# Chunkwise gated recurrence: differences of mids summed by TensorE, key products for two heads at once, masking after the turn, the last weight block rounded ahead of the silus

### Which function is being tuned?

```python
CHUNK = 16
def step(S, inp):
    qc, kc, vc, lc = inp
    b = jnp.cumsum(lc, axis=1)
    b_mid = b[:, CHUNK // 2 - 1:CHUNK // 2]
    qi = qc * jnp.exp(b - b_mid)
    ki = kc * jnp.exp(b_mid - b)
    A = jnp.einsum('bthd,bshd->bhts', qi, ki)
    A = jnp.where(mask, A, 0.0)
    o = jnp.einsum('bhts,bshv->bthv', A, vc) + jnp.einsum('bthd,bhdv->bthv', qc * jnp.exp(b), S)
    b_last = b[:, -1:]
    S = jnp.exp(b_last[:, 0])[..., None] * S + jnp.einsum('bshd,bshv->bhdv', kc * jnp.exp(b_last - b), vc)
    return S, o
...
o_f, s_f = gla_chunked(q, k[:, :, 0], i, log_f[:, :, 0], s0[:, 0])
o_b, s_b = gla_chunked(flip(q), flip(k[:, :, 1]), flip(i), flip(log_f[:, :, 1]), s0[:, 1])
o = rmsnorm(o_f + flip(o_b), o_norm) * jax.nn.silu(g)
out = o.reshape(B, T, D_MODEL) @ w_o
```

### What does the change do?

The triangular constants are followed by 48 more columns per direction (`steps`), so that `front`'s product gives the differences of the chunks' middle sums, already clamped to the sign needed, for the pairs of chunks that are used. ScalarE takes their exponential straight out of PSUM; VectorE's `differences` are gone. The key products take two heads in one instruction. The scores are copied out of PSUM unmasked by ScalarE, turned, and masked by VectorE as they are taken out of PSUM after the turn, 256 columns at a time. ScalarE rounds the halves of block 11 before the last two silus. The store that clears rows in memory reads `attn` for its zeros.

```diff
-                for h in range(HQ): ...
-                    mm(bank[h // 2][:, (P + NCH) * (h % 2):(P + NCH) * (h % 2 + 1)], l_tok[:, g, cols],
-                       cst[:, lo:lo + P + NCH], True, True)
+                    mm(bank[h // 2][:, SUMS * (h % 2):SUMS * (h % 2 + 1)], l_tok[:, g, cols], cst[:, lo:lo + SUMS], True, True)
...
             for j in range(4):
                 act.wait_ge(g_ready, j + 1)
                 if j == 2:
+                    for h in range(2):
+                        round_mixer(11, h)
                     act.wait_ge(g_ready, 4)
                 act.activation(sgT[j // 2][:, 2 * (j % 2):2 * (j % 2) + 2, :], bank[4 + j]..., ACT.Silu).then_inc(g_taken, 1)
-                round_mixer(10 + j // 2, j % 2)
+                if j < 2:
+                    round_mixer(10, j)
...
-                act.copy(pairs(gm[:, now, :], NCH), sums4[:, :, :, P:P + NCH]).then_inc(gm_done, 1)
...
+                act.activation(pairs(decay[:, now, :], STEPS), sums4[:, :, :, P + NCH:], ACT.Exp).then_inc(decay_done, 1)
...
-            def decays(b):
-                act.wait_ge(diff_done, b + 1)
-                act.activation(decay[:, b % 2, :], decay[:, b % 2, :], ACT.Exp).then_inc(decay_done, 1)
+            def take_scores(b):
+                for pair in range(2):
+                    act.wait_ge(ko_used, 2 * b + pair + 1)
+                    if b >= 2:
+                        act.wait_ge(at_turned, 2 * (b - 2) + pair + 1)
+                    act.copy(raw_scores[:, b % 2, 2 * pair:2 * pair + 2, :],
+                             bank[4 + pair].rearrange("p (a b) -> p a b", a=2)).then_inc(at_done, 1)
...
             for b in range(8):
                 if b < 7:
                     exponentials(b + 1)
-                    decays(b + 1)
+                take_scores(b)
                 if b:
                     take_outputs(b - 1)
                 if b == 7:
                     out_deviation(0)
                     out_deviation(1)
-                for pair in range(2):
-                    act.wait_ge(at_turned, 2 * b + pair + 1)
-                    if b >= 2:
-                        act.wait_ge(ro_done, b - 1)
-                    act.copy(attn[:, b % 2, 2 * P * pair:2 * P * (pair + 1)].rearrange("p (a b) -> p a b", b=CHUNK),
-                             bank[4 + pair].rearrange("p (a b) -> p a b", b=32)[:, :, 0:CHUNK]).then_inc(at_taken, 1)
...
+            def keys_out(b, pair):
+                n = b % 2
+                dve.wait_ge(decay_done, b + 1)
+                dve.wait_ge(kin_done, b + 1)
+                if b:
+                    dve.wait_ge(ko_used, 2 * (b - 1) + pair + 1)
+                hs = slice(2 * pair, 2 * pair + 2)
...
+                for half in range(2):
...
+                    last = dve.tensor_tensor(k_out[:, hs, :]...[:, :, cs, js, :], k_in[:, b % 2, :]...,
+                                             steps..., ALU.mult)
+                last.then_inc(ko_ready, 1)
+
+            def masked(b):
+                n = b % 2
+                mask = con("mask_" + "fb"[n]).bitcast(U32).rearrange("p (a b) -> p a b", b=CHUNK)
                 for pair in range(2):
+                    dve.wait_ge(at_turned, 2 * b + pair + 1)
                     if b >= 2:
+                        dve.wait_ge(ro_done, b - 1)
+                    dve.copy_predicated(attn[:, n, 2 * P * pair:2 * P * (pair + 1)]...,
+                                        mask.unsqueeze(1).broadcast_to([P, 2, NCH, CHUNK]),
+                                        bank[4 + pair]...[:, :, :, 0:CHUNK]).then_inc(at_taken, 1)
+
+            scaled(0)
+            keys_out(0, 0)
+            keys_out(0, 1)
+            dve.wait_ge(late_cleared, 16 * (NE + 1))
+            for b in range(8):
                 if b < 7:
                     scaled(b + 1)
+                    keys_out(b + 1, 0)
+                masked(b)
+                if b < 7:
+                    keys_out(b + 1, 1)
```

More of the change, by code:

```diff
@@ L50 @@
 SLOTS = 2 * P
+STEPS = 3 * NCH * NCH // 4
+SUMS = P + NCH + STEPS
 _CONST = {}
 _at = 0
-for _name, _n in (("ident", P), ("within_f", P), ("mids_f", NCH), ("within_b", P), ("mids_b", NCH),
-                  ("to_end_f", P), ("to_end_b", P), ("mask_f", 2 * P), ("mask_b", 2 * P), ("pick", 12),
+for _name, _n in (("ident", P), ("within_f", P), ("mids_f", NCH), ("steps_f", STEPS),
+                  ("within_b", P), ("mids_b", NCH), ("steps_b", STEPS),
+                  ("to_end_f", P), ("to_end_b", P), ("mask_f", P), ("mask_b", P), ("pick", 12),
                   ("iota", P), ("token", G), ("rot", QK), ("cos", P), ("sin", P)):
@@ L88, in constants @@
     put("mids_b", (s >= j + CHUNK // 2) * 1.0)
+    for way in "fb":
+        mids = c[:, _CONST["mids_" + way][0]:_CONST["mids_" + way][1]]
+        steps = np.maximum(mids[:, :, None] - mids[:, None, :], 0.0)
+        near, far = (slice(0, NCH // 2), slice(NCH // 2, NCH))[::1 if way == "f" else -1]
+        put("steps_" + way, np.concatenate([steps[:, far, :].reshape(P, -1), steps[:, near, near].reshape(P, -1)], axis=1))
     put("to_end_f", (s > t) * 1.0)
     put("to_end_b", (s < t) * 1.0)
[L94 to L97, removed]
+    put("mask_f", (s <= t) * 1.0)
+    put("mask_b", (s >= t) * 1.0)
     put("pick", (s % (P // 4) == t[:, :12]) * 1.0)
@@ L215, in hybrid_step @@
         state, o = cut(o, (2, HQ * P))
+        raw_scores, o = cut(o, (2, HQ, 2 * P))
         attn, o = cut(o, (2, HQ * P))
-        masked, o = cut(o, (2, HQ, 2 * P))
         gm_exp, o = cut(o, (2, HQ * NCH))
@@ L233, in hybrid_step @@
         edge = borrow((2, HQ * P))
-        gm = borrow((2, HQ * NCH))
-        decay = borrow((2, HQ * NCH * NCH))
+        decay = borrow((2, HQ * STEPS))
         k_out = borrow((HQ, NCH * P))
@@ L294, in hybrid_step @@
         ident = con("ident")
-        sums4 = psum[:, 0:2, 0:2 * (P + NCH)].rearrange("p a (b n) -> p a b n", b=2)
+        sums4 = psum[:, 0:2, 0:2 * SUMS].rearrange("p a (b n) -> p a b n", b=2)
         def pairs(v, n):
@@ L354, in hybrid_step @@
         fr_ready = sem("front_ready")
-        gm_done, diff_done = sem("mids_copied"), sem("diff_done")
         eq_done, ek_done, edge_exp, decay_done = (sem("eq_done"), sem("ek_done"), sem("edge_exp"),
@@ L360, in hybrid_step @@
         ko_ready, ko_used = sem("scaled_keys_ready"), sem("scaled_keys_used")
-        at_done, at_turned, at_taken = sem("attn_masked"), sem("attn_transposed"), sem("attn_taken")
+        at_done, at_turned, at_taken = sem("attn_copied"), sem("attn_transposed"), sem("attn_taken")
         ro_done, ro_taken = sem("rec_out_done"), sem("rec_out_taken")
@@ L381, in hybrid_step @@
         y_done = sem("rows_done")
-        zeros_set, late_cleared = sem("masked_zeroed"), sem("late_slots_cleared")
+        zeros_set, late_cleared = sem("attn_zeroed"), sem("late_slots_cleared")
         piece_landed = [sem(f"piece_landed{i}") for i in range(RAW)]
@@ L637, in _ @@
                 pool.dma_start(y_slots[late:late + P, :],
-                               masked[:, 0].rearrange("p h n -> p (h n)")).then_inc(late_cleared, 16)
+                               attn.rearrange("p a n -> p (a n)")).then_inc(late_cleared, 16)
             pool.wait_ge(gate_taken, 1)
@@ L1018, in front @@
                     pe.wait_ge(ek_done, b)
-                    pe.wait_ge(gm_done, b)
-                    if b <= 4:
-                        pe.wait_ge(edge_exp, b)
+                    pe.wait_ge(decay_done, b)
+                    pe.wait_ge(edge_exp, b)
                 for h in range(HQ):
@@ L1044, in scores @@
                 for h in range(HQ):
-                    pe.wait_ge(ko_ready, HQ * b + h + 1)
+                    if h % 2 == 0:
+                        pe.wait_ge(ko_ready, 2 * b + h // 2 + 1)
                     if b and h % 2 == 0:
@@ L1053, in scores @@
                                   k_out[:, h, P * c + lo:P * c + hi], True, True)
-                    last.then_inc(ko_used, 1)
+                    if h % 2:
+                        last.then_inc(ko_used, 1)
             def turn_scores(b):
@@ L1060, in turn_scores @@
                         h = 2 * pair + m // 2
-                        last = pe.transpose(bank[4 + pair][:, P * m:P * m + P], masked[:, b % 2, h, P * (m % 2):P * (m % 2) + P], ident)
+                        last = pe.transpose(bank[4 + pair][:, P * m:P * m + P], raw_scores[:, b % 2, h, P * (m % 2):P * (m % 2) + P], ident)
                     last.then_inc(at_turned, 1)
@@ L1475, in exponentials @@
                     act.wait_ge(edge_done, b - 1)
-                    act.wait_ge(diff_done, b - 1)
-                act.copy(pairs(gm[:, now, :], NCH), sums4[:, :, :, P:P + NCH]).then_inc(gm_done, 1)
-                if b >= 2:
-                    act.wait_ge(ko_used, HQ * (b - 1))
+                    act.wait_ge(ko_used, 2 * (b - 1))
                 act.activation(pairs(q_in[:, now, 0:HQ * P], P), sums4[:, :, :, 0:P], ACT.Exp).then_inc(eq_done, 1)
```

(43 more changed lines are left out.)

### What did one profiled run look like?

The page is one execution under the profiler, slowest core; times in us unless marked ns, Lnnn a source line. Parts: engine busy times, 40 slices in busy tenths (PEclk is TensorE's granted clock), DMA queues, the critical chain, the costliest instruction groups (busy, mean ns, idle before and its releaser), DMA issues.

```text
span 1660.2 us, 23141 instructions
## 1 busy us (share of the span) xinstructions
PE 1595.7 (96%) x8983; PEld 1322.0 (80%) x8983; DVE 1172.9 (71%) x1155; ACT 974.7 (59%) x980; POOL 39.4 (2%) x39
## 2 busy tenths in 40 slices
PE   6999999999899788899999999999999999999997
PEld 4755889989789668888888888888888888888885
DVE  2126364444674594688888888888888888888987
ACT  1124353333573444676776767767777776867774
POOL 0000000000001010000000000000000000000001
PEclk8999999999899999899999999999999999999999
DMA  9659249766458015599999999999999999999994
GB/s 364 248 186 324 97 167 349 281 224 235 149 200 297 22 46 183 203 394 382 371 381 371 379 373 383 367 383 381 364 388 373 374 382 377 374 367 369 377 379 144
DMA packets 201203, 498.36 MB, mean 300 GB/s; under 512 B 8575, under 2 KB 12078, under 8 KB 186798
## 3 DMA queue, kind: packets, MB, share of 16 engines
q1 hardware_dynamic: 193886, 477.27, 78.2%
q0 software_dynamic: 3984, 14.17, 2.5%
q10 hardware_dynamic: 3264, 5.97, 1.0%
HBM read 485.69 MB, written 11.69 MB: 300 GB/s over the span
## 4 chain that ended last, share of the span: by engine, by line
PE 52%; DVE 6%; issue 4%; ACT 3%; DMA 0%; DVEq 0%; ACTq 0%; POOLq 0%
PE banks L704 50%; DVE weights_low L2012 2%; ACT weights_high L1548 2%; PE banks L1187 1%; DVE ring L1975 1%; DVE hidden_low L2114 1%; DVE tokens_low L2025 1%; DVE arena L2110 0%; PE banks L1156 0%; DVE arena L1985 0%; DMA arena<-in_state_hgrn 0%; PE banks L1126 0%; DVE ring L1947 0%; DMA out<-arena 0%; DVE ring L1945 0%
## 5 line engine op out<-in xcount | busy, mean ns | idle before, releaser
L2012 DVE TENSOR_TENSOR weights_low<-pieces,weights_high 128x2048 fp32r<-128x2048 f32 x336 | 753.9, 2284 | 131.1 <-ACT weights_high L1548 131.1
L1548 ACT CAST weights_high<-pieces 128x2048 fp32r<-128x2048 f32 x336 | 624.8, 1913 | 31.1 <-PE banks L704 25.1
L704 PE MATMUL banks<-weights_high,tokens_high 128*128 128x512 f32 x896 | 354.4, 396 | 0.7 <-DVE tokens_low L2025 0.7
L704 PE MATMUL banks<-weights_low,tokens_high 128*128 128x512 f32 x896 | 349.9, 391 | 0.0
L704 PE MATMUL banks<-weights_high,tokens_low 128*128 128x512 f32 x896 | 348.6, 389 | 0.0
L704 PEld LDWEIGHTS banks<-weights_low,tokens_high 128*128 128x128 f32 x896 | 168.1, 188 | 36.1
L704 PEld LDWEIGHTS banks<-weights_high,tokens_high 128*128 128x128 f32 x896 | 168.8, 188 | 33.7 <-issue 0.8
L704 PEld LDWEIGHTS banks<-weights_high,tokens_low 128*128 128x128 f32 x896 | 168.5, 188 | 33.6
L704 PE MATMUL banks<-weights_high,hidden_high 128*128 128x512 f32 x448 | 175.8, 392 | 2.9 <-DVE hidden_low L2114 2.9
L704 PE MATMUL banks<-weights_low,hidden_high 128*128 128x512 f32 x448 | 174.6, 390 | 0.0
L704 PE MATMUL banks<-weights_high,hidden_low 128*128 128x512 f32 x448 | 174.4, 389 | 0.0
(11 more groups left out here) (259 smaller groups left out, 2109.5 us busy)
## 6 DMA issues: line engine op xcount, KB each, us to landing
pieces<-in_moe_w SPq DMA_DIRECT2D x336, 1024.0 KB, 7.6
ring<-in_w_ada SPq DMA_DIRECT2D x24, 2048.0 KB, 9.5
ring<-in_ffn_w SPq DMA_DIRECT2D x15, 2048.0 KB, 9.3
ring<-in_hg_w_f SPq DMA_DIRECT2D x4, 2048.0 KB, 18.7
expert_rows<-arena POOLq DMA_DIRECT2D x9, 512.0 KB, 7.8
ring<-in_mla_w_o SPq DMA_DIRECT2D x2, 2048.0 KB, 7.8
ring<-in_hg_w_i SPq DMA_DIRECT2D x2, 2048.0 KB, 7.9
ring<-in_hg_w_q SPq DMA_DIRECT2D x2, 2048.0 KB, 7.9
```

The source lines that it names most:

```text
L704: return pe.matmul(o_, lhsT=l, rhs=r, start=start, stop=stop, skip_group_check=True)
L1548: act.copy(parts_hi[:, p % PARTS, :], raw[:, p % RAW, :]).then_inc(rounded, 1)
L2012: dve.tensor_tensor(parts_lo[:, p % PARTS, :], raw[:, p % RAW, :], parts_hi[:, p % PARTS, :].bitcast(F32), ALU.subtract).then_inc(split, 1)
```

### How fast was the old version?

| what | us |
|---|---|
| median of 3 runs (lowest, highest) | 1666.53 (1661.46, 1670.93) |
| profiled execution, its time and its span | 1662.01, 1660.2 |
| first and last start of VectorE's key products | 567.33, 626 |
| from one pass's first key product to the next's (583.36, 591.04, 598.70) | 7.7 |
| VectorE busy from 573.0 to 628.2 (of 55.2) | 53.70 |
| ScalarE busy in the same stretch | 20.86 |
| TensorE in a pass: `outputs` 587.71 to 589.60, `turn_scores` to 590.55, `front` of a pass of `g` = 1 to 592.16 | 1.9, 0.95, 1.6 |
| TensorE in a pass: products of one head's scores, x4 in a pass | 0.47 to 0.54 |
| product of `to_end` in `front`, only for `g` = 0 | 1.02 |
| `front(0)` starts; `front(1)` starts | 557.5, 566.87 |
| granted clock of TensorE, 564.7 to 573.0 and 573.0 to 628.2 | 0.68, 1.00 |
| state stores of pass 3 taken over by ScalarE; state landed and `outputs(4)` goes on | 606.2, 613.48 |
| `outputs(7)` starts; output product starts | 634.33, 637.26 |

### Faster or slower?

Change in run time: -0.32%.

The changed kernel takes 1661.15 us (median of 13 runs, 1657.91 to 1666.63), the kernel before 1664.67 us in the same series (13 runs, 1661.13 to 1670.93). The ratio is 0.9968, 95% interval 0.9955 to 0.9982: faster, by about 0.3%, where 13 us (0.8%) were forecast.

A forecast was written before the change was run, and what follows sets the result against it. VectorE bounded the eight passes before; TensorE was to bound them after. Gains of 4.7 + 1.5 + 1 + 4.5 - 1.5 + 3 = 13.2 us gave 1653 us, 8 times in 10 between 1645 and 1660.

The forecast's parts named there:

- VectorE's pass shrinks to about 6 us: In the recurrence's eight passes, VectorE, starting a pass every 7.7 us, would need about 6.0 us without differences, with paired key products.
- TensorE takes over as the bound: In the passes, TensorE needs 7.4 us (context) or 6.6 (latent); gains about 1 us for context, 4.5 for latent.
- The strongest way to slower: Copy, turn and mask on three engines close every pass at 9.5 us, giving 1677 us; slower had chance 0.02.
- The state load gives back 1.5 us: After pass 3's state is taken, store and load still take 7.3 us, so the wait gives back 1.5 us.
- The casts and the first differences leave the path: Ahead of the passes, two 1.9 us casts leave ScalarE's path and 0.9 us of differences VectorE's: 4.7 us gained.
- The clock stays up in `front(1)`: A shorter idle stretch of TensorE should keep its clock up in `front(1)`, where 0.68 was granted: 1.5 us gained.
- Direct masking frees the tail: At the end VectorE masks directly, so `outputs(7)` no longer waits behind ScalarE's deviations: 3 us gained.

### Why was the prediction wrong?

**Main cause.** The change took 13.3 us of work from VectorE, but the eight passes did not get shorter: 55.99 us from the first to the last pass's key products, against 55.67 before. The buffer `edge`, of which there are two, may only be rewritten when the output products of two passes earlier have read it, and TensorE runs these behind the next scores. In the kernel before ScalarE waited there too (3.23 us ahead of the exponential at 589.80 us), and VectorE's key products stood behind its product into `edge`. But this chain was no longer than VectorE's own 7.7 us of work. In the context group it was just as long: the exponential was done at 590.40 us, and VectorE started its product into `edge` at 590.43 without a wait. In the latent group it had 0.6 us to spare. These are the lines of ScalarE and VectorE before:

```profile
589.80 0.60 ACT L1487 ACTIVATE ring<-banks 128x512 f32<-128x512 f32 x1 [3.23 <-PE banks L704]
```

```profile
590.43 0.69 DVE L1951 TENSOR_TENSOR ring<-ring,arena 128x512 f32<-128x512 f32 x1
591.04 3.83 DVE L1975 TENSOR_TENSOR ring<-ring 128x512 f32<-128x512 f32 x8
```

The change made VectorE's work shorter, to about 6 us, and this chain longer. In the context group the copy of the scores now stands behind the exponential on ScalarE, and TensorE can't turn the scores or go on to the next `front` before the copy: 7.2 us of TensorE's work and 1.2 us for the exponential and the first half of the copy make 8.4 us a pass. In the latent group the masking now stands between the two halves of the key products, behind the product into `edge`, and TensorE gets the keys of two heads at once: from that product to the end of the outputs that release the next one it took 7.01 us before and takes 7.74, which makes 7.8 us a pass. With a third buffer for `edge` and nothing else the passes fell to 6.0 to 7.0 us, up to the one with the state load, and the kernel took 1652.13 us instead of 1661.15 (ratios to before 0.9918 and 0.9968, intervals 0.9896 to 0.9940 and 0.9955 to 0.9982). With two buffers, but `edge` written behind the copy of the scores and behind the masking, it took 1655.69 (0.9941, 0.9920 to 0.9962; the interval just overlaps the changed kernel's, while the stage is 65.35 us against 75.68).

The Trainium skill, Perfetto Trace Analysis, section "Tensor Engine Instruction", says that ScalarE and VectorE are strictly first in, first out. The trace agrees: the copy whose scores were complete at 582.2 us started at 584.78, behind an exponential that waited 2.23 us for something else. The same page, section "Optimization Strategy", reads a gap that repeats for a stretch as a possible sign of too few buffers. That agrees as well: VectorE's products into `edge` waited 2.31, 2.24, 1.80, 1.80, 3.31 and 1.80 us in six passes running, and the third buffer took all six waits away. It was one way of two: with two buffers and the other order the stage got as short.

Point by point:

- *VectorE's pass shrinks to about 6 us.* Right. Removing the differences, pairing the key products and halving the masked columns was put at 0.9, 0.3 and 0.55 us. VectorE is 1.66 us less busy in a pass; the key products of a pass went from 3.83 to 3.56 us (0.27), one masking from 732 to 438 ns.
- *TensorE takes over as the bound, 7.4 us in the context group and 6.6 in the latent one; the passes give 5.5 us.* This step failed. It summed the work of each engine and took the largest, without walking the waits in the new order of ScalarE and VectorE. Passes 1 to 6 lost 2.3 us instead. What the step describes came about with the third buffer, where TensorE was busy 32.66 of 33.5 us at 7.0 and 6.0 to 6.2 us a pass; even there its terms were 0.4 to 0.6 us too high. The sum was also not added up rightly: 1.9, 1.9, 0.95, 1.6, 0.3 and 1.02 us make 7.7 for the context group, not 7.4, so that by these terms that group had nothing to give.
- *The strongest way to slower was a chain of copy, turn and mask at 9.5 us a pass.* The right neighbourhood, but with no wait named that closes the chain, and with a price too high: 8.4 and 7.8 were measured. It was called a way to a slower kernel, and it ended as the reason for a small gain.
- *The state load gives back 1.5 us.* Not in the changed kernel, which was too slow to reach it early (its wait is 1.24 us, 1.62 before). With the third buffer it is 2.96 us, 1.3 more than before: the term was about right for passes at the forecast speed.
- *The casts and the first differences leave the path ahead of the passes, 4.7 us.* Right: 8.47 to 3.50 us, that is 5.0. The rounding alone gives 4.35 of it in the trace of the kernel before with that edit.
- *The clock stays up in `front(1)`, 1.5 us.* Not in the profiled execution: the granted clock was 0.63 from 562.0 to 566.2 us. It was 1.00 there in the kernel before with the early rounding alone and in the changed kernel with `edge` written later, so that term is no part of every execution.
- *Direct masking frees the tail, 3 us.* This step failed too. The wait that it named did shrink: `outputs(7)` waited 2.34 us for ScalarE before and 0.54 us for VectorE's masking after. But the tail, from the last pass's first key product to the output product, became 16.19 us from 14.26. VectorE's last masking waits 7.64 us, because the sums for the norm, `outputs(6)` and the turn stand ahead of it on TensorE, and the output product, which before followed `outputs(7)` at once, now waits 1.36 us for its operand from VectorE. With the third buffer, where the clock stayed up, the tail is 13.65 us: from the sums to `outputs(7)` it is 1.8 us shorter than before (5.18 against 6.98), but up to the sums 0.7 longer (5.07 against 4.35), as the masking of the pass before stands between the two halves of the last key products, and from `outputs(7)` to the output product 0.5 longer (3.40 against 2.93). With two buffers and `edge` written later it is 14.72 us. In the changed kernel the clock fell on top of it: the sums took 3.78 us instead of 1.98.

The last masking of the changed kernel, and the sums of the norm on TensorE, from the timelines of both engines:

```profile
630.19 0.88 DVE L1978 COPY_PREDICATED arena<-cst,banks 128x256 f32<-128x256 uint32 x2 [7.64 <-PE banks L1065]
```

```profile
620.65 1.15 PE L708 MATMUL banks<-ring 128*32 128x128 f32 x32 [2.14 <-DVE arena L1978]
622.61 1.51 PE L708 MATMUL banks<-ring 128*32 128x128 f32 x32 [0.81 <-DVE ring L1964]
624.05 3.78 PE L708 MATMUL banks<-arena,ones 128*128 128x512 f32 x4
```

The total of the forecast, 13.2 us, is close to what the stage gains with the third buffer (12.5 us). That is partly luck, since the terms of the clock and of the tail were wrong there as well, and pass 0 and the passes behind it gave more (6.9 us together, the state load's cost taken off, against 4.0 forecast).

One thing stays open. The stage of the profiled execution gained 2.7 us, while the ratio of the times stands for 5.3 us (0.0032 of 1664.67), with 3.0 to 7.5 in its interval. The clock's drops, which go with 1.0 us of idle time of VectorE behind `front(1)` and with 1.8 us more for the sums, may be absent in other executions; that was not measured.

### What carries over to other kernels?

When work is moved to another engine or to another place in an engine's order, the busy sums say what may be gained, and the waits in the new order say what is: for each instruction that waits, ask which instruction now stands behind it and did not before. A wait for a buffer to be read costs nothing as long as the chain through it is no longer than the work of the engine that bounds the stage, and a trace without idle time on that engine doesn't show how close the chain is: here it was 0.03 us in one group of tokens. So read the slack, from the end of the release to the start of what it releases, before the bounding engine is made faster or something urgent is queued behind the wait. One more buffer, or the same wait further back in the order, brought 0.5% or 0.3% over the changed kernel by the ratios, the second one not clear of the noise, for a few lines of code.

### What did the runs show of the hardware that was not expected?

The same idle gap of TensorE did not always cost the clock. After 2.01 us of idle time before `front(1)`, the changed kernel with the third buffer was granted 0.66 of full speed, and the one with `edge` written later 1.00, so a mix of the two levels, 1.2 and 2.4 GHz, in the one and all 2.4 GHz in the other. These are the windows of the two kernels: start and end, length, busy time of TensorE's matmuls, of its weight loads, of VectorE, ScalarE and GpSimd with the counts, then the granted clock, the share of the DMA engines and GB/s:

```profile
562.00:566.50 4.50, 4.19 (x14) 2.61 (x14) 4.33 (x6) 0.14 (x1) 0.00 (x0) 0.66 0.00 0
```

```profile
562.00:566.50 4.50, 2.56 (x14) 1.93 (x14) 3.91 (x6) 1.76 (x4) 0.00 (x0) 1.00 0.00 0
```

The first window holds `front(1)`, the second all but its last quarter of a microsecond. Its product of 512 columns took 1.91 us in the first and 1.02 in the second. Somewhat longer gaps did not decide it either: the full level was kept after 2.63 us of idle time before `front(1)` in the kernel with the early rounding alone (1.00 from 562.0 to 566.5 us), and after 2.59 us at the state load in the kernel with `edge` written later (the turn behind it took 1.04 us); with the third buffer it was lost after 2.96 us there (1.91 us for the same turn). The Trainium skill, TensorE: Matmul & The Clock Gate, section "Part 1: The HAM clock gate", says of the rise to the full level that its point shifts from run to run. What is seen here is the fall, in two kernels that issue the same products ahead of the gap and behind it, and it shifted too. So a gain that rests on the clock after a short gap is not to be counted on.

Beside the columns, VectorE's key products have a fixed part: the mean times of 417 ns at 256 columns, 685 at 512 and 1218 at 1024 give 1.04 to 1.05 ns a column and about 150 ns beside them. Halving their number took away four fixed parts a pass, 0.6 us by these figures, but saved 0.27 us (3.83 to 3.56). The rest was hidden before already: the eight key products of a pass add up to 4.40 us by their mean times and took 3.83.
